# A streaming encoder layer on eight cores: the order of the setup, of the weight traffic in the first pass, and of the last pass

## The chip, the cores and the metric

The kernel runs on the 8 cores of one Trainium2 chip, each core with its own program instance and no traffic between them. Every core has TensorE (PE, the matmul array), VectorE (DVE), ScalarE (ACT), GpSimd (POOL), SyncE (SP, which here only starts DMAs) and 16 DMA engines shared by its queues. The metric is the device time of the slowest core, in microseconds; the runs of the kernel before have a median of 3444.28 us.

## The reference

One layer is computed for 8 prompts of 8192 positions (one prompt per core) and for 32 sample streams of 32 positions (four streams per core, 128 rows). D is 1024, the two branches are 512 wide, the FFN 2816.

```python
h = rmsnorm(x, g_mix)
z = h @ w_in + b_in                       # a_lin, a_gate, u, v, gate a, gate b
g_a, g_b = sigmoid(z[ga]), sigmoid(z[gb])
glu = a_lin * sigmoid(a_gate)
yc  = depthwise_causal(concat(conv_hist, glu), w_dw, b_dw)       # 31 taps
y_a = silu(layernorm(yc)) @ w_a_out + b_a_out
vn  = layernorm(v)
y_b = (u * spatial_gating(vn, w_s, b_s)) @ w_b_out               # 128x128 lower triangle
x   = x + (g_a * y_a + g_b * y_b) @ w_o
h2  = rmsnorm(x, g_ffn)
x   = x + (silu(h2 @ w_ffn_in[:F]) * (h2 @ w_ffn_in[F:])) @ w_ffn_out
y   = rmsnorm(x, g_final)
```

Beside y, the last 30 GLU rows of each stream and the normalised v rows of the sample streams are returned.

## The kernel before

A prompt is cut into 16 pieces of 512 positions. A pass (variable t, 0 to 15) does the whole layer for one piece; pass 0 also carries the 128 sample rows (called S), so its matmuls come in pairs, 512 and 128 columns wide. Weights don't fit on the chip: they are cut into 29 stages of at most 1 MB in bf16 and stream through a ring of four slots (`ring`). The list LOADS holds the order of all stage loads. Before pass 0 there are a_gate, a_lin, v and u for piece 0; a pass then loads ga0, ga1, gb0, gb1, a_gate and a_lin (of the next piece), a_out, b_out, u (next piece), wo0, wo1, v (next piece), fi0 to fi10, fo00 to fo12. The last pass has no next piece, so a_gate, a_lin, u and v drop out.

The first time a stage is needed, GpSimd loads it from the float32 weights `wts` with a cast to bf16 (`cast_in`, L1341), and SyncE writes the slot back to the DRAM scratch `wscr` (`write_back`, L1430). Each later time SyncE loads it from there (`ring_in`, L1437). Both wait until TensorE has read what the slot held (`slot_read`, L422), and a slot that was cast is reused only when its write-back is done. SyncE goes through LOADS in order (L1461): for a cast stage it waits for the cast to land and starts the write-back, for another it starts the reload. Loads of x stand between them at fixed places: the rows for the next statistics (`load_stat`, xst), the transposed x (`load_xT`, 2 MB), and, behind a_out, the residual rows xa, whose wait is for the store of the previous output from the same tile (d_y).

Each engine has a program of its own with an order written out by hand, and semaphores between them. PSUM has eight banks that are given out in the order of the list `order` (L316 to L350): a group takes the bank of the group eight places before it and waits until that one has been evacuated (`take_bank`, L490).

Setup: ScalarE squares the eight 128-row blocks of transposed x of piece 0 and S into two buffers sq0, and waits before block k for the add of block k-1 (L877). VectorE adds them up (L1152), behind the identity copy and `diagonals(1)`, a 31x128x128 diagonal tile for the conv on TensorE. The identity comes from GpSimd, behind its wait for input block 1 and its first cast. ScalarE then starts six loads of vectors broadcast over the partitions (bvin, gffb, gfb, gvb, bvb, bsb; L882 to L887). TensorE sums over partitions (rs0), ScalarE takes the root, VectorE the reciprocal of all 640 columns and makes hT, prompt and sample block by block. TensorE starts with three gate groups for prompt and sample side by side, then the fourth, lin, v, three of the four conv channel blocks as matmuls with diagonal weights (L653), and u. VectorE waits for all vector loads (L1167) before its GLU (L1046). It does the fourth conv block tap by tap (`conv_to`), 60 of 62 steps, before it turns the row sums of w_s into the tile cst (L1193), which frees a PSUM bank that the last u group needs.

In a pass TensorE does ga (8 groups), gb 0 to 3, transposes of the conv result (`conv_rows`, yt), gb 4 to 7, gate of the next piece, the spatial gating (`spatial`, sgu), transposes back (`conv_channels`, sa), lin, a_out and b_out (ao, bo), u, wo, then v of the next piece between transposes of the new h (`to_hT`), the FFN (fg, fu, 22 pairs) and two halves of the output (fo0, fo1). VectorE makes the statistics of yt, GpSimd the root (`conv_root`, L1370), ScalarE the normalised rows yctm (`conv_norm`, L846) and the silu (L858). VectorE spreads the 124 conv steps of the next pass over its free time; the last ones alternate with `norm3` (L1128), which finishes the output rows of the pass before, and GpSimd stores these (`store_y`, L1381) before it does conv_root. `first_ffn` (L615) starts the first FFN group of passes 1 to 15 with three tiles of hT, and pass 0 waits for all five tiles (L734).

## Time and profile before

| what | us |
|---|---|
| median of 3 runs | 3444.28 |
| lowest and highest run | 3441.57, 3457.39 |
| the profiled execution | 3469.31 |
| its span on the slowest core (core 2) | 3467.7 |
| spans of die 0 (cores 0 to 3) | 3455.6, 3458.0, 3467.7, 3458.4 |
| spans of die 1 (cores 4 to 7) | 3426.0, 3433.9, 3437.0, 3430.7 |
| TensorE busy on core 2 | 3336.7 |
| VectorE busy | 2480.1 |
| ScalarE busy | 1017.5 |

The span runs from the first to the last instruction of a core; the profiled execution's own time is 1.6 us longer. A busy time says how long an engine had an instruction in work. The granted clock is TensorE's, as a share of 2.4 GHz. The idle time of an engine matters only if the chain of work that ends last goes through it.

### The profile page before, as it was taken

Reading aid. Unit: us, or ns where it says so; the run is one execution under the profiler, and the core shown is the slowest. Engines: PE = TensorE matmul, PEld = TensorE weight load, DVE = VectorE, ACT = ScalarE, POOL = GpSimd, SP = SyncE. Lnnn points to the kernel's source line nnn. Section 1 sums busy time; section 2 is a strip of 40 time slices with the busy share of each in tenths; the row PEclk is TensorE's granted clock in tenths of the full one; section 3 lists DMA queues with packets and bytes.
Section 4 is the critical chain, followed back from the end, with each engine's and each line's share of the span. In section 5 each row is a group of like instructions: output and inputs, shape, how many; then the busy total and the mean of one; then the engine's idle time right before and its main releaser. Section 6 shows DMA issues by size and latency. Waiting matters only on the chain.

```text
span 3467.7 us, 51151 instructions; the slowest of 8 cores (3426.0 to 3467.7 us)
## 1 busy us (share of the span) xinstructions
PE 3336.7 (96%) x16586; PEld 1577.8 (45%) x16918; DVE 2480.1 (72%) x4038; ACT 1017.5 (29%) x1661; POOL 195.5 (6%) x281
## 2 busy tenths in 40 slices
PE   4879999999999999999999999999999999999999
PEld 2535444444444444444444444444444444444443
DVE  5557667786777778777677877767787776778622
ACT  2322141332324133232413323241332324132221
POOL 0000100101010010101001010100101010010100
PEclk9989999999999999999999999999999999999987
DMA  9799964645556464555646455564645545454432
GB/s 223 141 230 206 229 223 162 223 172 203 195 165 221 161 225 171 203 195 164 216 162 229 171 203 195 162 219 162 229 171 204 194 166 217 163 190 155 179 122 103
DMA packets 114754, 652.36 MB, mean 188 GB/s; under 512 B 17088, under 2 KB 17344, under 8 KB 57280
## 3 DMA queue, kind: packets, MB, share of 16 engines
q1 hardware_dynamic: 96960, 585.11, 49.4%
q0 software_dynamic: 16672, 61.87, 8.2%
q8 instruction: 143, 2.34, 0.3%
q10 hardware_dynamic: 864, 2.10, 0.2%
q14 instruction: 115, 0.94, 0.1%
HBM read 614.35 MB, written 64.56 MB: 196 GB/s over the span
## 4 chain that ended last, share of the span: by engine, by line
PE 83%; issue 5%; DMA 4%; DVE 4%; ACT 2%; POOL 1%; DVEq 0%; SPq 0%; ACTq 0%; POOLq 0%
PE ps L504 51%; PE ps L761 16%; PE ps L721 6%; PE ps L707 3%; PE ps L702 3%; DMA ring<-wts 2%; DMA ring<-wscr 1%; DMA bsb<-b_s 1%; PE ps L621 1%; DVE hT L1102 1%; PE ps L530 1%; PE ps L611 1%; POOL se L1364 1%; ACT yctm L851 1%; ACT hT L826 1%
## 5 line engine op out<-in xcount | busy, mean ns | idle before, releaser
L504 PE MATMUL ps<-hT,ring 128*128 128x512 bf16 (+1 forms) x9410 | 2017.0, 373 | 30.3 <-DMA ring<-wscr 6.9
L504 PEld LDWEIGHTS ps<-hT,ring 128*128 128x128 bf16 x9624 | 922.2, 98 | 1093.7 <-issue 83.5
L1009 DVE SCALAR_TENSOR_TENSOR acc<-gl,vcol,acc 128x512 f32<-128x512 bf16 x1769 | 1212.9, 747 | 0.2 <-issue 0.2
L761 PE MATMUL ps<-ring,RR 128*128 128x512 bf16 x2709 | 601.8, 381 | 4.6 <-DMA ring<-wts 1.3
L956 ACT ACTIVATE sgt<-ps 128x512 bf16<-128x512 f32 (+1 forms) x374 | 214.7, 578 | 850.2 <-PE ps L504 825.4
L761 PEld LDWEIGHTS ps<-ring,RR 128*128 128x128 bf16 x2772 | 272.0, 98 | 331.7 <-issue 15.7
L1286 DVE TENSOR_TENSOR RR<-ps,sgt 128x512 bf16<-128x512 f32 (+1 forms) x374 | 249.3, 667 | 208.6 <-PE ps L504 176.5
L772 ACT ACTIVATE RR<-ps,vcol 128x512 bf16<-128x512 f32 (+1 forms) x340 | 223.3, 669 | 248.7 <-PE ps L504 247.1
L721 PE MATMUL ps<-ring,hT 128*128 128x512 bf16 x1024 | 229.2, 382 | 5.1 <-DVE hT L1258 2.0
L821 ACT ACTIVATE junk<-xa 128x1024 bf16<-128x1024 f32 x61 | 64.2, 1053 | 549.2 <-DVE xa L1309 549.2
L1111 DVE TENSOR_TENSOR xa<-ps,xa 128x512 f32<-128x512 f32 x130 | 89.6, 690 | 161.1 <-PE ps L721 161.1
L1295 DVE TENSOR_TENSOR xa<-ps,xa 128x512 f32<-128x512 f32 x65 | 44.7, 687 | 198.3 <-PE ps L761 198.3
L721 PEld LDWEIGHTS ps<-ring,hT 128*128 128x128 bf16 x1040 | 102.0, 98 | 130.2 <-issue 16.4
L530 PE MATMUL ps<-ring,hT 128*128 128x512 bf16 x504 | 123.1, 389 | 27.2 <-DMA ring<-wscr 15.3
L772 ACT ACTIVATE usb<-ps,vcol 128x512 bf16<-128x512 f32 x68 | 45.1, 668 | 343.8 <-PE ps L504 343.8
L702 PE MATMUL ps<-ycsb,ring 128*128 128x512 bf16 (+1 forms) x527 | 134.0, 371 | 5.0 <-ACT ycsb L864 4.1
L707 PE MATMUL ps<-usb,ring 128*128 128x512 bf16 (+1 forms) x543 | 135.1, 371 | 0.2 <-issue 0.2
L808 ACT ACTIVATE junk<-xa 128x1024 bf16<-128x1024 f32 x65 | 68.7, 1057 | 176.6 <-DVE xa L1111 176.6
L1124 DVE SCALAR_TENSOR_TENSOR htm<-xa,rs_,gffb 128x1024 bf16<-128x1024 f32 x65 | 83.5, 1284 | 43.8 <-PE ps L600 35.3
L1364 POOL TENSOR_SCALAR se<-ss 128x1 f32<-128x1 f32 x61 | 48.1, 788 | 1010.3 <-ACT junk L821 1010.2
L1248 DVE SCALAR_TENSOR_TENSOR t<-ps,vcol,RR 128x512 bf16<-128x512 f32 (+1 forms) x136 | 98.3, 723 | 6.0 <-PE ps L702 4.3
L1253 DVE TENSOR_TENSOR t<-ps,RR 128x512 bf16<-128x512 f32 (+1 forms) x136 | 89.6, 659 | 2.8 <-PE ps L707 1.0
(127 smaller groups left out, 1805.1 us busy)
## 6 DMA issues: line engine op xcount, KB each, us to landing
ring<-wscr SPq DMA_DIRECT2D x405, 1024.0 KB, 5.9
xa<-xp SPq DMA_DIRECT2D x64, 512.0 KB, 10.1
xst<-xp SPq DMA_DIRECT2D x60, 512.0 KB, 8.5
xT<-xt SPq DMA_DIRECT2D x15, 2048.0 KB, 14.7
yp<-xa POOLq DMA_DIRECT2D x60, 512.0 KB, 7.4
ring<-wts POOLq DMA_DIRECT2D x27, 1024.0 KB, 17.0
wscr<-ring SPq DMA_DIRECT2D x27, 1024.0 KB, 11.9
ring<-wscr SPq DMA_DIRECT2D x30, 768.0 KB, 5.2
```

What stands on the lines that cost most here:

```text
L504: ins = pe.matmul(psf(b, width(m)), lhsT=W[:, kc, w0:w0 + 128], rhs=h[:, kc, cols(m)], start=(kc == 0), stop=(kc == 7))
L530: ins = pe.matmul(psf(b), lhsT=h[:, kc, tcol(m, i)], rhs=W[:, kc, :], start=(kc == 0), stop=(kc == 7))
L702: ins = pe.matmul(psf(b, width(m)), lhsT=Wa[:, kc, c * 128:(c + 1) * 128], rhs=sa[:, kc, cols(m)], start=(kc == 0), stop=(kc == 3))
L707: ins = pe.matmul(psf(b, width(m)), lhsT=Wb[:, kc, c * 128:(c + 1) * 128], rhs=ybin[:, kc, cols(m)], start=(kc == 0), stop=(kc == 3))
L721: ins = pe.matmul(psf(b), lhsT=h_now[:, kc, tcol(m, i)], rhs=W[:, kc, :], start=(kc == 0), stop=(kc == 7))
L761: ins = pe.matmul(psf(b), lhsT=RR[:, j, tcol(m, i)], rhs=W[:, kk, :], start=(j == 0), stop=(j == NJ - 1))
L772: act.activation(out=out, in_=psf(bank(stage, m, i), width(m)), func=func, bias=bias).then_inc(ev_[stage], 1)
L956: act.activation(out=sgt[:, n % 2, 0:width(m)], in_=psf(bank("fg", m, 2 * s + jj), width(m)), func=AF.Silu).then_inc(ev_["fg"], 1)
L1009: dve.scalar_tensor_tensor(out=dst, in0=src, scalar=w, in1=a, op0=ALU.mult, op1=ALU.add).then_inc(sig, 1)
L1111: dve.tensor_tensor(out=xa[:, k, h * 512:(h + 1) * 512], in0=psf(bank("wo", m, 2 * i + h)), in1=xa[:, k, h * 512:(h + 1) * 512], op=ALU.ad ...
L1248: dve.scalar_tensor_tensor(out=t1[:, tb, 0:T], in0=psf(bank("ao", m, c), T), scalar=col("b_a_out", c), in1=RR[:, c, cols(m)], op0=ALU.add, ...
L1286: dve.tensor_tensor(out=RR[:, j, cols(m)], in0=psf(bank("fu", m, j), T), in1=sgt[:, n % 2, 0:T], op=ALU.mult).then_inc(ev_["fu"], 1)
```

## The change

Six edits. Setup: the identity is made before GpSimd waits for input; a Sqrt in front loads ScalarE's table; squares run one add further ahead; the reciprocal, hT and the gate groups are done for the prompt first and for S after it; diagonals(3) moves behind the first v tile; cst comes after 30 conv steps. First pass: a write-back whose next load is a reload is put behind that reload (stages gb1, b_out, wo1 and the last one, fo12); the first FFN group of pass 0 is done like in the other passes. Last pass: the transposes yt move ahead of gb, six gb groups go before the spatial gating and two behind the transposes sa; norm3 and the stores move behind the conv statistics and conv_root; eight more conv steps go before the last adds of pass 14; the first four FFN groups are done for three tiles, then, behind the transposes of the fourth tile, for that tile.

```diff
@@ order of the PSUM banks
-        order += [("gate", m, i) for i in range(4) for m in ITERS[0]]
+        order += [("gate", m, i) for m in ITERS[0] for i in range(4)]
...
+            else:
+                order += yt_keys(t)
+                order += [("gb", m, i) for m in M for i in range(6)]
+                order += sgu_keys(t)
+                order += sa_keys(t)
+                order += [("gb", m, i) for m in M for i in range(6, 8)]
...
+            else:
+                order += [("hT2", t, i) for i in range(3)]
+                order += [(st, t, j) for j in range(2) for st in ("fg", "fu")]
+                order += [("hT2", t, 3)]
@@ TensorE
+            def last_tiles(t):
+                W = weights(t, "fi0")
+                for i in range(3):
+                    to_hT(t, i)
+                four = [("fg", 0, 0), ("fu", 0, 256), ("fg", 1, 128), ("fu", 1, 384)]
+                banks = []
+                for a, n in ((0, 3), (3, 1)):
+                    if a == 3:
+                        to_hT(t, 3)
+                    pe.wait_ge(ev_["hT2"], cnt("hT2", t, a + n - 1))
+                    for x, (stage, j, w0) in enumerate(four):
+                        if a == 0:
+                            banks.append(take_bank(stage, t, j))
+                        for kc in range(8):
+                            ins = pe.matmul(ps[:, banks[x], a * 128:(a + n) * 128],
...
+            banks = [take_bank("gate", 0, i) for i in range(4)]
             for kc in range(8):
                 pe.wait_ge(s_h, h_value(0, kc))
-                for m, i in three:
...
+            for i in range(4):
+                project("gate", S, i, W, i * 128, first=(i == 0))
...
-            pe.wait_ge(c_dg, 3)
             pe.wait_ge(ev_["lin"], cnt("lin", 0, 3))
             for cc in DG:
+                pe.wait_ge(c_dg, cc)
...
+                else:
+                    conv_rows(t)
+                    gb_groups(t, 0)
+                    W = weights(t, "gb1")
+                    for i in range(4):
+                        if i == 2:
+                            spatial(t)
+                            conv_channels(t)
+                        project("gb", t, 4 + i, W, i * 128)
...
-                            if t > 0 and s == 0 and jj == 0:
+                            if s == 0 and jj == 0 and m != S:
                                 first_ffn(m, W)
@@ ScalarE
+            act.activation(out=se[:, 0, 4:5], in_=epst[:], func=AF.Sqrt)
...
-                    act.wait_ge(s_add0, k - 1)
+                    act.wait_ge(s_add0, max(1, k - 2))
...
+                else:
+                    conv_norm(t)
+                    gb_sigmoid(t, 4)
+                    gb_sigmoid(t, 5)
+                    conv_silu(t)
+                    gb_sigmoid(t, 6)
+                    gb_sigmoid(t, 7)
@@ VectorE
-            dve.wait_ge(ev_["rs0"], 2)
-            dve.reciprocal(out=rsb[:], in_=rsb[:]).then_inc(s_rsb0, 1)
+            dve.wait_ge(ev_["rs0"], 1)
+            dve.reciprocal(out=rsb[:, 0:512], in_=rsb[:, 0:512]).then_inc(s_rsb0, 1)
...
+            dve.wait_ge(ev_["rs0"], 2)
+            dve.reciprocal(out=rsb[:, 512:640], in_=rsb[:, 512:640]).then_inc(s_rsb0, 1)
+            dve.wait_ge(s_rsb0, 2)
+            for k in range(8):
                 dve.scalar_tensor_tensor(out=hT[0][:, k, 512:640], in0=xts_sb[:, k, :],
...
             diagonals(2)
-            diagonals(3)
...
-            for m, i in tiles(0):
+            for j, (m, i) in enumerate(tiles(0)):
                 v_stats(m, i)
                 v_root(m, i)
+                if j == 0:
+                    diagonals(3)
...
-            conv_to(0, 60)
+            conv_to(0, 30)
...
+                if not more:
+                    conv_to(t, len(TAPS[t]))
                 if t > 0:
                     for j, x in enumerate(tiles(t - 1)):
                         conv_to(t, 112 + 3 * j)
-                        norm3(*x)
+                        if more:
+                            norm3(*x)
                 conv_to(t, len(TAPS[t]))
...
                 conv_shift(t)
+                if not more:
+                    for x in tiles(t - 1):
+                        norm3(*x)
...
-                conv_to(t + 1, 106)
+                conv_to(t + 1, 106 if t + 1 < LAST else 114)
@@ GpSimd
             pool.wait_ge(c_mem, 6)
-            pool.wait_ge(d_x0[1], 16)
-            cast_in(0)
             pool.affine_select(out=ident_f[:], in_=ones_f[:], pattern=[[-1, 128]],
...
+            pool.wait_ge(d_x0[1], 16)
+            cast_in(0)
...
                 for x in tiles(t - 1):
                     root3(*x)
+                if t == LAST:
+                    conv_root(t)
                 for x in tiles(t - 1):
                     store_y(*x)
-                conv_root(t)
+                if t < LAST:
+                    conv_root(t)
@@ SyncE
-                if g <= CAST_LAST and is_cast(g):
+                back = g <= CAST_LAST and is_cast(g)
+                if back and is_cast(g + 1):
                     write_back(g)
-                else:
+                elif not back:
                     ring_in(g)
+                    if g - 1 <= CAST_LAST and is_cast(g - 1):
+                        write_back(g - 1)
```

## Rows read from the trace of the kernel before

**Rows 1.** The page, its first part: busy us, share of the span, instructions.
```profile
PE 3336.7 (96%) x16586; PEld 1577.8 (45%) x16918; DVE 2480.1 (72%) x4038; ACT 1017.5 (29%) x1661; POOL 195.5 (6%) x281
```

**Rows 2.** View of all cores: span, mean granted clock of TensorE.
```profile
core 2: 3467.7 us, clock 0.982
```

**Rows 3.** Waits of TensorE, 0 to 450 us: us in total, times, longest.
```profile
PE ps L630 <- DVE acc L1152: 29.1, 1, 29.1
PE ps L530 <- DMA ring<-wscr: 15.3, 1, 15.3
PE ps L530 <- DVE gl L1046: 11.0, 1, 11.0
PE ps L504 <- DMA ring<-wscr: 6.9, 2, 4.5
PE ps L504 <- DVE cst L1193: 6.3, 1, 6.3
...
PE ps L504 <- ACT hT L826: 2.6, 1, 2.6
PE ps L721 <- DMA ring<-wts: 1.9, 1, 1.9
```

**Rows 4.** Waits of TensorE, 700 to 3240 us.
```profile
PE ps L621 <- ACT hT L826: 5.3, 13, 0.7
```

**Rows 5.** Timeline of TensorE, last pass: start, us, ..., idle before and its releaser.
```profile
3244.91 20.88 PE L504 MATMUL ps<-hT,ring 128*128 128x512 bf16 x94
3265.63 1.06 PE L552 MATMUL ps<-ident_b,ycsb 128*128 128x128 bf16 x16
...
3282.55 1.76 PE L702 MATMUL ps<-ycsb,ring 128*128 128x512 bf16 x4 [4.07 <-ACT ycsb L864]
...
3300.24 16.96 PE L721 MATMUL ps<-ring,hT 128*128 128x512 bf16 x63 [2.03 <-DVE hT L1258]
```

**Rows 6.** Windows: five engines' busy, clock, DMA, GB/s; core 2, then core 0.
```profile
20.00:67.00 47.00, 22.69 (x130) 12.04 (x132) 24.56 (x24) 11.43 (x25) 0.63 (x1) 0.93 0.98 227
...
3300.00:3468.00 168.00, 157.11 (x620) 66.92 (x632) 38.26 (x62) 33.68 (x62) 0.00 (x0) 0.80 0.31 114
...
60.00:370.00 310.00, 285.84 (x1618) 145.98 (x1616) 169.84 (x347) 86.27 (x161) 20.83 (x28) 0.79 0.84 188
3300.00:3456.00 156.00, 143.88 (x692) 65.98 (x690) 51.92 (x86) 33.65 (x62) 0.00 (x0) 0.98 0.35 125
```

**Rows 7.** Chain that ended last, 0 to 420 us: start, us, what.
```profile
30.00 37.52 DMA bsb<-b_s
...
198.85 12.15 DMA ring<-wts
...
213.96 29.86 DMA ring<-wscr
...
401.71 10.52 DMA ring<-wscr
```

**Rows 8.** Timelines of ScalarE and VectorE in the setup.
```profile
19.43 0.63 ACT L878 ACTIVATE ycsb<-xT 128x512 f32<-128x512 f32 x1 [1.09 <-DVE acc L1152]
...
12.38 4.29 DVE L1014 TENSOR_TENSOR xa<-ident_b,vcol 128x3968 bf16<-128x3968 bf16 x1
```

**Rows 9.** Last pass: line L1131; timelines of VectorE, GpSimd, SyncE.
```profile
L1131 DVE SCALAR_TENSOR_TENSOR xa<-xa,rs_,gfb x4: 1276/1276/1277, 3249.8 to 3259.3; 128x1024 f32<-128x1024 f32 x4
...
3271.80 0.17 DVE L1092 SCALAR_TENSOR_TENSOR lnb<-mv,lr 128x4 f32<-128x4 f32 x1 [1.77 <-POOL lr L1378]
...
3261.14 0.53 POOL L1385 DMA_DIRECT2D yp<-xa  x1 [2.64 <-DVE xa L1131]
...
3269.49 0.33 SPq L1489 DMA_DIRECT2D xa<-xp  x1
```

**Rows 10.** Timeline of TensorE on core 4.
```profile
229.26 3.57 PE L530 MATMUL ps<-ring,hT 128*128 128x512 bf16 x8 [4.41 <-DMA ring<-wscr]
...
399.55 23.55 PE L504 MATMUL ps<-hT,ring 128*128 128x512 bf16 x94 [4.50 <-DMA ring<-wscr]
```

More of the change, by code:

```diff
@@ L343, in build_program @@
             order += [("wo", m, 2 * i + h) for m, i in tiles(t) for h in range(2)]
-            order += after_wo(t)
-            for s in range(11):
+            if more:
+                order += after_wo(t)
+            else:
+                order += [("hT2", t, i) for i in range(3)]
+                order += [(st, t, j) for j in range(2) for st in ("fg", "fu")]
+                order += [("hT2", t, 3)]
+            for s in range(0 if more else 1, 11):
                 for m in M:
@@ L454, in h_value @@
         def h_value(m, k):
-            return 2 * (k + 1) if m == 0 else H_BASE[m] + k + 1
+            return {0: 0, S: 8}.get(m, H_BASE.get(m)) + k + 1
         TAPS = {t: [] for t in range(NIT)}
@@ L502, in project @@
                     if first:
[L503 removed]
+                        pe.wait_ge(s_h, h_value(m, kc))
                     ins = pe.matmul(psf(b, width(m)), lhsT=W[:, kc, w0:w0 + 128],
@@ L632, in tensor_program @@
             W = weights(-1, "a_gate")
-            three = [(m, i) for i in range(3) for m in ITERS[0]]
-            banks = {x: take_bank("gate", *x) for x in three}
+            banks = [take_bank("gate", 0, i) for i in range(4)]
             for kc in range(8):
                 pe.wait_ge(s_h, h_value(0, kc))
-                for m, i in three:
-                    ins = pe.matmul(psf(banks[m, i], width(m)), lhsT=W[:, kc, i * 128:i * 128 + 128],
-                                    rhs=hT[0][:, kc, cols(m)], start=(kc == 0), stop=(kc == 7))
+                for i in range(4):
+                    ins = pe.matmul(psf(banks[i]), lhsT=W[:, kc, i * 128:i * 128 + 128],
+                                    rhs=hT[0][:, kc, 0:TP], start=(kc == 0), stop=(kc == 7))
                     if kc == 7:
                         ins.then_inc(pe_["gate"], 1)
-            for m in ITERS[0]:
-                project("gate", m, 3, W, 384)
+            for i in range(4):
+                project("gate", S, i, W, i * 128, first=(i == 0))
             lin_groups(0)
@@ L726, in tensor_program @@
                     W = weights(t, "v")
-                for stage, m, i in after_wo(t):
+                for stage, m, i in after_wo(t) if more else []:
                     if stage == "v":
@@ L733, in tensor_program @@
                 T2 = tiles(t)
-                if t == 0:
-                    pe.wait_ge(ev_["hT2"], cnt("hT2", *T2[-1]))
+                if not more:
+                    last_tiles(t)
                 for s in range(11):
                     W = weights(t, "fi%d" % s)
+                    if s == 0 and not more:
+                        continue
                     for m in M:
                         for jj in range(2):
-                            if t > 0 and s == 0 and jj == 0:
+                            if s == 0 and jj == 0 and m != S:
                                 first_ffn(m, W)
                             else:
+                                if s == 0 and jj == 0:
+                                    pe.wait_ge(ev_["hT2"], cnt("hT2", S, 0))
                                 project("fg", m, 2 * s + jj, W, jj * 128)
@@ L775, in gate_sigmoids @@
             def gate_sigmoids(t, chunks):
-                for i in chunks:
-                    for m in ITERS[t]:
+                for m in ITERS[t]:
+                    for i in chunks:
                         gated("gate", m, i, RR[:, 16 + i, cols(m)], AF.Sigmoid, col("b_in", 4 + i))
@@ L924, in scalar_program @@
                         gb_sigmoid(m, c)
-                for c in range(4, 8):
-                    gb_sigmoid(M[0], c)
-                conv_norm(t)
-                for m in M[1:]:
+                if more:
                     for c in range(4, 8):
-                        gb_sigmoid(m, c)
-                if more:
+                        gb_sigmoid(M[0], c)
+                    conv_norm(t)
+                    for m in M[1:]:
+                        for c in range(4, 8):
+                            gb_sigmoid(m, c)
                     gate_sigmoids(t + 1, range(4))
-                conv_silu(t)
-                if more:
+                    conv_silu(t)
                     u_rows(t + 1)
+                else:
+                    conv_norm(t)
+                    gb_sigmoid(t, 4)
+                    gb_sigmoid(t, 5)
+                    conv_silu(t)
+                    gb_sigmoid(t, 6)
+                    gb_sigmoid(t, 7)
                 for m, i in T2:
@@ L1204, in vector_program @@
                         conv_to(t, 112 + 3 * j)
-                        norm3(*x)
+                        if more:
+                            norm3(*x)
                 conv_to(t, len(TAPS[t]))
@@ L1210, in vector_program @@
                 conv_shift(t)
+                if not more:
+                    for x in tiles(t - 1):
+                        norm3(*x)
                 if t == 0:
```

31 lines of the change are left out of this document (16 added, 15 removed).

## The prediction

> **What bounds the kernel now.** The page comes first. TensorE is busy for 96% of the span [rows 1], so time can only come from its pauses and from stretches in which it runs slowly. The view of all cores follows, because the metric is the slowest one: core 2 has 3467.7 us at a mean granted clock of 0.982 [rows 2]. Then the waits of TensorE, by stretch. In the first 450 us they add up to some 90 us [rows 3]: 29.1 before the first matmul, then 11.0 for the GLU on VectorE, 6.3 for the cst tile, 6.9 for two ring loads (2.4 for u, 4.5 for ga0 of the second pass), 1.9 for wo1, 15.3 for v, 2.6 for hT. Between 700 and 3240 us nearly nothing is left (5.3 us in 13 times) [rows 4], so nothing in the thirteen passes there can pay. The last pass has pauses again [rows 5]: 4.07 us before a_out, 2.03 before wo. The windows say how fast TensorE ran: core 2 has a granted clock of 0.80 from 3300 us to its end, core 0 has 0.79 from 60 to 370 us instead [rows 6], both between the levels 0.50 (1.2 GHz) and 1.00 (2.4 GHz). The chain of waits names what ends the early pauses, mostly DMAs [rows 7].
>
> **A, squares and the first gate groups.** The step of the squares loop is 1.92 us (0.63 + 0.29 of work and 1.09 waiting for the add) and VectorE's diagonals(1) holds it up until 16.6 (12.38 + 4.29) [rows 8]. Letting ScalarE run one add further ahead brings the step near the add itself, about 1.0 us: six steps save 5.5. The identity and so diagonals(1) no longer wait for ScalarE's input and the first cast, which is worth up to 3.7 more. The Sqrt table is loaded in the shadow of the input loads. The first matmul thus comes about 9 us earlier. Prompt columns ahead of sample columns save a few more before the gates; the lin groups end well over 10 us earlier. But then TensorE meets the same wall: VectorE's GLU waits for bsb, the last vector load, issued at 30.00 and landing 37.52 us later, 1.6 us before the v groups start after their 11.0 us wait [rows 3, 7]. So only the shift of that landing counts. ScalarE issues the vector loads behind its squares, hence 9 us earlier, but the DMA engines are 0.98 busy from 20 to 67 us [rows 6], and what the loads get early they take from casts. Bounds: 0 and 9. I take 6.5, nearer to 9: the large transfers behind them (xT of pass 1, issued once hT is there) move forward too.
> By the Trainium skill (DMA: Bandwidth & Descriptors, Issuing engines are not separate DMA queues) transfers started by different engines run interleaved on the same 16 engines; taken strictly with the 0.98, the landing would move by 0 and A would be worth nothing. That is rival 1.
>
> **B, cst after 30 taps instead of 60, diagonals(3) behind the first v tile.** diagonals(3) adds 4.3 us [rows 8] to VectorE ahead of the taps, and 30 steps fewer ahead of cst take off some 14, so cst is written some 9 us earlier and the 6.3 us wait of the last u group goes [rows 3]. Its diag is read by the third cv group, over 13 us after the first v tile, so the 4.3 us are hidden; its make_h comes 4 us later where 20 are spare. After a pause eight 128x512 matmuls took 3.57 us [rows 10] against 1.8 at the rate of the last pass (20.88 us for 94) [rows 5], so each pause that goes gives 1.8 more. B: 8.1; bounds 3 and 8.5.
>
> **C, write-backs behind reloads, around v.** SyncE issues v's reload at 213.96, because the write-back of wo1 ahead of it waits for that cast, issued at 198.85 and landing 12.15 later [rows 7]; the slot was free at about 198.5. In the new order SyncE passes two xst loads, xT (2 MB) and v, then the write-back: v is issued at about 203. It is still behind the same 4 MB in its queue (wo0's write-back, xst, xT) with wo1's cast beside them. Before, 5 MB of that queue needed from 211.1 to 243.8, 32.8 us; from 200.5 the same gives 233.3. Four MB more beside wo1's cast will delay it by some 4 us (to 215), and TensorE then has 17.4 us of wo until 233: v starts at 233.5 instead of 244.06. u's reload likewise no longer stands behind b_out's write-back, but its 2.4 us only turn into a longer wait for wo1. C: 10.5, and 1.8 for the clock. Bounds: 5 (wo1's cast lands 10 later) and 19.6 (no wait left between ao and v: 2.4 + 1.9 + 15.3).
>
> **D, end of the first pass.** ga0's reload was issued at 401.71, right behind the last cast's write-back, and landed 10.52 later, 4.5 us after TensorE was ready [rows 3, 7]. It now goes ahead of that write-back, but while the last cast is still in flight, and 1 MB costs that cast some 4 us. I take 2 of bounds 0 and 4.5. **E**: the first ffn group of pass 0 now starts with three tiles and leaves the sample tile for later: 2.2 of the 2.6 us of [rows 3]; bounds 0 and 2.6. Passes 1 to 14 have the same order as before: 0.
>
> **F, last pass.** The transposes move ahead of gb. With 8 of the 12 groups of 20.88 us the ga groups end at 3258.8 instead of transposes at 3265.6 [rows 5]; VectorE has the taps ready, since eight of them were put ahead of fo1's adds and norm3 (4 x 1.28) behind the statistics. lnb follows the transposes by 6.2 us (3265.63 to 3271.80) [rows 5, 9]: 3265.0. conv_norm, gb 4 and 5, sgu, the second transposes and silu then end at about 3276, sgu's VectorE part at 3277, and a_out could start at 3277 instead of 3282.55. But norm3 now ends at 3270 instead of 3260.6, the four stores follow it, SyncE's xa loads wait for the stores and b_out's reload stands behind these on SyncE. The last store was issued at 3261.14 and the last xa load, which waits for it, at 3269.49 [rows 9]; now the store goes at 3270.3, the xa load at 3275 to 3278.7, and b_out lands 5 us behind, at 3280 to 3284. a_out waits for b_out. I take 3281, 1.5 us gained. The FFN split gives nothing, because its first matmuls wait for the third tile on ScalarE as before, and puts one tile's transposes, 0.7 us, behind them instead of ahead. F: 0.8; bounds +4 (slower) and -5.
>
> **The sum** for core 2: 6.5 + 8.1 + 12.3 + 2 + 2.2 + 0.8 = 31.9. I take off 2 for DMA backlog that an earlier TensorE meets in the FFN stages. That 2 comes from core 4, which started v at 229.26, 14.8 us before core 2, and ga0 of pass 1 at 399.55, 12.9 us before [rows 10]. So 30 from 3469.3 us: 3439.3 for the profiled execution. The runs shown have a median of 3444.28. The 25 us between are about what core 2 lost at its end: 157.1 us busy there at 0.80 [rows 6] would be some 30 shorter at 1.00. A core slowed early, like core 0, has no cst wait to lose and little at D: 6.5 + 7 (of C) + 2.2 + 0.8, 16.5. Either kind may be the slowest; the mean of 30 and 16.5 is 23, so about **3421 us**.
>
> **Rivals.** (1) The vector loads land no earlier: A is 0, the rest stays, about 17 us gained, 3427. For it: the DMA share of 0.98; against it: they were issued last, and move as a whole.
> (2) The first pass is bound by its casts: what B, C and E bring is waited for again at the last casts or at ga0. Then about 10 us are left (A in part and D), 3434. For it: D's waits are on DMA already; against it: core 4.
> (3) Slower: in the last pass a_out waits for b_out until 3284 or longer, TensorE pauses 8 us at one go, restarts at 0.50 and then gets 0.81 for the rest, as core 2 did before. The price is the 28 to 30 us of [rows 6] and 3 of wait; it decides the sign once it exceeds the 23 gained: 3421 + 28 + 3 = 3452. For it: cores 2 and 0 show that 0.8 follows pauses at different places, and the stall is new. Against it: core 0 had the same pauses in its last pass and kept full clock.
> By the Trainium skill (TensorE: Matmul & The Clock Gate, Part 1) three cores of a die in dense matmuls take the die to 13/16 of the clock. The 0.8 stretches agree with that figure. If it held throughout, all passes would be slow and shorter pauses would only make it likelier; core 2 spent the passes between at full clock, so I leave it inside rival 3.
> (4) The reload of v gains nothing since xT stands ahead of it (C near 5) while all else holds: 3427, inside the forecast's range.
>
> **How the numbers follow.** Forecast 0.60 (with rival 4), its own range 3408 to 3430; rival 1 0.15, rival 2 0.16, rival 3 0.09. Below 3408 all waits of C and F would have to go. The range that holds 8 in 10: 3403 to 3442. This measurement can tell about 0.5%, 17 us, from no change. Faster by more (below 3427): nearly all of the forecast, half of rival 1: 0.67. Within: the rest of rivals 1 and 2, most of 3: 0.28. Slower: 0.05.
>
> **What would show it.** A: the waits of TensorE start with about 20 us instead of 29.1, and bsb lands near 61. B: no wait on cst. C: v's reload issued near 203, its wait under 3 us, wo1's wait larger than 1.9. D: ga0's wait half. E: first ffn matmuls with 384 columns in pass 0. F: a_out waits for a ring load, and starts near 3281 less the 30 of before. The forecast is wrong if v's wait stays above 8 us, if ga0 of pass 1 starts less than 15 us earlier on cores at full clock, or if the last pass ends later than it does now relative to its ga groups.

## The result: 10 us gained, where 23 were forecast

The changed kernel takes 3439.70 us (median of 21 runs; the kernel before, in the same runs, 3449.83). The ratio is 0.9971, with an interval of 0.9961 to 0.9980. The forecast was 3421 us from 3444, a ratio of 0.993. Times well above both, up to 4071 us, belong to executions in which a whole die ran at a lower clock; the ratios leave them out.

The view of all cores of the changed kernel (span, mean granted clock), which answers to [rows 2]:
```profile
core 2: 3426.9 us, clock 0.991
...
core 4: 3438.9 us, clock 0.986
```
Core 2, on which the sum was made, lost 40.8 us. Of these 16.9 are in its last pass (222.8 us before, 205.9 now), which ran at a granted clock of 0.80 from 3300 us on before and at full speed now.

The slowest core is now core 4. It spent 2843.5 us in passes 1 to 14, where core 0 spent 2829.8. Its granted clock falls to 0.81 once in each of these passes, for 4 to 8 us, 75 us in all. One of these stretches, core 4 (five engines' busy time, clock, DMA share, GB/s):
```profile
1015.00:1019.50 4.50, 4.50 (x19) 1.85 (x18) 4.50 (x7) 1.58 (x3) 0.53 (x1) 0.81 1.08 310
```
75 us at 0.81 instead of 1.00 cost some 14 us (an estimate), which is the whole difference from core 0. Core 5 has the same stretches, cores 6 and 7 have eleven over the whole span. No other kept trace has one in each pass, neither that of the kernel before nor that of any experiment, so whether the change or the chip brings them stays open. In the 14 executions of the changed kernel that the ratio counts, the mean clock of core 5 is 0.987 to 0.992, and that of cores 0 to 3 is 0.990 to 0.994.

One table says where the time went. Each figure is a median over the 8 cores, in us from the start of the span, read from TensorE's timelines. "Control" is the kernel before, run again beside e6 to e8.

| start of | before | control | after |
|---|---|---|---|
| first v group | 67.8 | 67.3 | 58.6 |
| first transposes (yt) | 148.2 | 148.2 | 130.5 |
| first a_out | 179.2 | 177.4 | 163.8 |
| first wo | 211.0 | 208.7 | 202.9 |
| v of the second pass | 240.1 | 239.0 | 222.2 |
| ga of the second pass | 408.6 | 407.9 | 386.5 |
| last pass, ga to the end (cores at full clock) | 196.0 to 199.4 | 195.3 to 199.7 | 202.5 to 207.0 |

The first pass thus gained 22 us on the median core, about as forecast (29 for core 2, some 15 for a core like core 0). Passes 1 to 14, for which 0 was forecast, took 2834.7 us instead of 2830.0, mostly by the clock just shown. And the last pass, in which 0.8 was to be gained, lost about 9. How far such a figure can be trusted: in the runs of e1 to e3, on another chip, the first pass of the changed kernel ended at 392.6 to 393.4 and not at 386.5, while the starts up to the transposes agree within 1 us in most runs. At v of the second pass a difference of under 3 us between chips, and at ga one of under 7, thus says little.

The waits of TensorE on core 2 of the changed kernel, 0 to 450 us (total, times, longest), answer to [rows 3]; the last four lines are those of 3190 to 3450 us:
```profile
PE ps L662 <- DVE acc L1201: 21.3, 1, 21.3
PE ps L759 <- DMA ring<-wts: 15.6, 1, 15.6
PE ps L540 <- DVE gl L1095: 9.4, 1, 9.4
...
PE ps L610 <- ACT vg L884: 2.9, 1, 2.9
PE ps L514 <- DMA ring<-wscr: 2.8, 2, 1.9
...
PE ps L740 <- DMA ring<-wscr: 13.7, 1, 13.7
PE ps L640 <- ACT hT L868: 3.5, 2, 2.2
PE ps L759 <- DVE hT L1318: 2.0, 1, 2.0
PE ps L610 <- DVE htm L1173: 1.7, 1, 1.7
```
The waits for v (15.3) and for cst (6.3) are gone. The wait for wo1 (L759, a cast by GpSimd's queue) grew from 1.9 to 15.6. In the last pass there is a new one, 13.7 for b_out, and the split FFN (L640) waits twice for a tile.

The chain of waits of the changed kernel, core 2, last pass (start, us, what), shows how the 13.7 come about:
```profile
3242.32 3.68 DVE xa L1180 x3
...
3246.55 7.18 DMA yp<-xa
3253.79 0.33 SPq L1555
3254.21 10.62 DMA ring<-wscr
3264.83 0.45 issue
3265.28 1.86 PE ps L740 x4
```
Read it upwards. a_out at 3265.28 waited for b_out's reload, which took 10.62 us. Its issue at 3254.21 stood behind SyncE's last xa load, that behind the last store (7.18), and that behind norm3 (L1180). The DMA view of the same core, 3235 to 3270 us (40 slices of 0.875 us: busy tenths, then GB/s), shows what was there to be used meanwhile:
```profile
DMA  0000000000594999998999799998999898997940
GB/s 0 0 0 0 0 0 0 0 0 0 220 379 192 393 309 229 295 309 342 393 332 215 155 257 346 290 239 262 262 346 309 272 225 234 365 328 290 440 187 0
```
For the first 8.75 us no DMA engine moves anything; then stores, xa loads and reloads come all at once. That is a blocked queue and not a lack of bandwidth.

The windows of core 2 (five engines' busy time, clock, DMA share, GB/s) of the kernel before:
```profile
70.00:150.00 80.00, 73.33 (x485) 40.03 (x492) 50.63 (x117) 28.21 (x54) 5.43 (x7) 0.93 0.80 145
150.00:220.00 70.00, 62.13 (x381) 32.08 (x387) 37.91 (x85) 22.18 (x37) 5.06 (x7) 0.95 0.88 206
220.00:300.00 80.00, 58.66 (x373) 31.12 (x378) 43.03 (x80) 24.07 (x47) 4.99 (x7) 0.85 0.85 212
```
and of the changed one:
```profile
70.00:150.00 80.00, 77.39 (x578) 44.37 (x577) 53.62 (x116) 35.22 (x68) 6.22 (x8) 1.00 0.99 182
150.00:220.00 70.00, 49.40 (x269) 23.74 (x268) 33.08 (x73) 13.39 (x22) 2.14 (x3) 0.85 0.98 254
220.00:300.00 80.00, 76.83 (x541) 42.66 (x540) 56.63 (x104) 27.73 (x54) 6.42 (x9) 0.98 0.93 192
```
The DMA share between 70 and 220 us rose from 0.80 and 0.88 to 0.99 and 0.98. I read this so: an earlier TensorE frees weight slots earlier and so fills the gaps in the transfers, and hardly any gaps are left to fill.

### The profile page after: what moved, and what is told of

It is laid out like the page before. It is cut to its first block, busy times and chain, and to the rows that moved or that the text cites. A ratio compares the mean times of both kernels' runs of the same rounds, so it can differ in the third digit from the quotient of the medians.

```text
span 3438.9 us, 51565 instructions; the slowest of 8 cores (3410.3 to 3438.9 us)
## 1 busy us (share of the span) xinstructions
PE 3341.4 (97%) x16950; PEld 1576.6 (46%) x16950; DVE 2479.0 (72%) x4039; ACT 1017.3 (30%) x1663; POOL 184.8 (5%) x281
## 4 chain that ended last, share of the span: by engine, by line
PE 88%; DMA 7%; issue 2%; DVE 2%; ACT 1%; SPq 0%; DVEq 0%; POOL 0%; ACTq 0%; POOLq 0%
PE ps L514 55%; PE ps L803 16%; PE ps L759 7%; PE ps L740 3%; PE ps L745 3%; DMA ring<-wts 3%; DMA xst<-xp 2%; DMA wscr<-ring 1%; PE ps L653 1%; PE ps L540 1%; ACT hT L868 1%; PE ps L621 1%; DMA ring<-wscr 0%; PE ps L585 0%; PE ps L562 0%
## 5 line engine op out<-in xcount | busy, mean ns | idle before, releaser
L759 PE MATMUL ps<-ring,hT 128*128 128x512 bf16 x1040 | 230.7, 383 | 19.1 <-DMA ring<-wts 15.6
L759 PEld LDWEIGHTS ps<-ring,hT 128*128 128x128 bf16 x1040 | 102.4, 99 | 145.2 <-issue 27.1
L540 PE MATMUL ps<-ring,hT 128*128 128x512 bf16 x520 | 123.8, 383 | 10.8 <-DVE gl L1095 10.8
L1291 DVE SCALAR_TENSOR_TENSOR ps<-ps,vcol,cst 128x512 f32<-128x512 f32 x64 | 48.1, 752 | 77.1 <-PE ps L585 77.1
L1424 POOL TENSOR_SCALAR se<-ss 128x1 f32<-128x1 f32 x61 | 40.0, 655 | 1009.9 <-ACT junk L863 1009.9
```

Of the source, the lines that this page charges most:

```text
L540: ins = pe.matmul(psf(b), lhsT=h[:, kc, tcol(m, i)], rhs=W[:, kc, :], start=(kc == 0), stop=(kc == 7))
L759: ins = pe.matmul(psf(b), lhsT=h_now[:, kc, tcol(m, i)], rhs=W[:, kc, :], start=(kc == 0), stop=(kc == 7))
```

## Experiments

The theory after the two traces: (1) the last pass loses 9 us, most by b_out's reload behind stores and xa loads, some by the FFN split; (2) in the first pass the new order of write-backs moved a wait from v to wo1 and gained nothing; A and B gained all. The rivals stand in the expectations. Where no interval is given, the executions are too few to compare totals, and only stages are compared, each from one trace.

**e1_lastold.** The last pass' order of before, all else changed:
```diff
-                order += yt_keys(t)
-                order += [("gb", m, i) for m in M for i in range(6)]
+                order += [("gb", m, i) for i in range(4) for m in M]
+                order += yt_keys(t)
+                order += [("gb", m, i) for m in M for i in range(4, 8)]
...
-                if not more:
-                    for x in tiles(t - 1):
-                        norm3(*x)
```


> The changed kernel with the last pass exactly as before (transposes behind gb 0 to 3, norm3 and stores ahead of the conv statistics, no FFN split); setup and first pass as changed. Theory 1 (the last pass as changed costs what the first pass gains): from the start of the last pass's ga groups to the end of the core it takes 196 to 197 us again, as the cores at full clock did before, instead of 202.5 to 207 in the changed kernel, and the time falls by 9 us against the changed kernel, to about 20 us under the kernel before (ratio 0.994). Theory 2 (the last pass is not the cause, the steady passes are, by clock stretches of 0.81): this segment changes but the time stays within 3 us of the changed kernel's.

Measured: ratio 0.9934 (0.9906 to 0.9961). The last pass takes 195.3 to 200.2 us again. The part of the change that was left is worth 0.66%, 23 us, and the new last pass took away about a third of that: 7.5 us by the medians of the stage (198.1 against 205.6). The ratios differ by more, 13 us; passes 1 to 14, which are the same here, take 2828.8 us against the 2834.7 of the changed kernel's trace, so a part of the 13 can be the clock.

**e2_bout_first.** In the last pass alone, SyncE's four xa loads go behind the reload of wo0, and so behind b_out's:
```diff
-                if t >= 0 and name == "a_out":
+                if t >= 0 and name == ("a_out" if t < LAST else "wo0"):
                     for i in range(4):
```


> The changed kernel with one condition in SyncE's program changed: in the last pass the four xa loads, which wait for the stores of the pass before, stand behind the reload of wo0 instead of behind that of a_out, so b_out's and wo0's reloads pass them. Theory 1 (b_out's reload is late because it stands behind loads that wait for stores): TensorE's wait for it, 9.9 to 13.7 us, goes; a_out starts 34 to 36 us after the pass's first ga group instead of 40.5 to 44.2 (before: 37.6 to 38.3), and the segment from ga to the end falls from about 205.5 to 198. Theory 2 (the order of transposes, gb and silu itself is late): another wait of 4 us or more stands there, on VectorE's sgu or ScalarE's silu, and a_out starts no earlier than 38.

Measured: ratio 0.9908 (0.9878 to 0.9938). Waits of TensorE in e2's last pass, core 2 (3190 to 3450 us):
```profile
PE ps L640 <- ACT hT L868: 3.5, 2, 2.2
PE ps L759 <- DVE hT L1318: 2.1, 1, 2.1
PE ps L610 <- DVE htm L1173: 1.7, 1, 1.7
PE ps L740 <- DVE usb L1296: 1.5, 1, 1.5
```
Of the 13.7 us 1.5 are left, now on VectorE's gated rows. From ga to a_out it takes 32.0 us on every core, against 37.6 to 38.3 before and 40.5 to 44.2 in the changed kernel, and the last pass 191.8 to 193.4. The reloads of its SyncE between 3225 and 3262 us, core 2 (view of the ring's tiles):
```profile
L1509 SPq DMA_DIRECT2D ring<-wscr x4: 319/320/320, 3227.7 to 3249.3; - x4
DMA to landing us min/median/max: 4.7/5.1/6.4
```
Four go out by 3249.3, each within 4.7 to 6.4 us, in the time in which the changed kernel's SyncE stood still. So the new order of the last pass is worth 6 us up to a_out, and it lay hidden under a stall that cost 8 to 12.

**e3_nosplit.** The first FFN groups of the last pass as in the other passes:
```diff
-                order += [("hT2", t, i) for i in range(3)]
-                order += [(st, t, j) for j in range(2) for st in ("fg", "fu")]
-                order += [("hT2", t, 3)]
+                order += after_wo(t)
```


> The changed kernel with the FFN split of the last pass undone (all four tiles transposed first, then the first group with three and one tile as in the other passes); everything else as changed. If the split costs what the waits of the two traces say (1.3 us for the fourth tile's hT, 0.6 us of transposes and a slow restart), the stretch from the first wo matmul to the last output half is 114.3 to 115.9 us again instead of 118.0 to 119.7, so 3 to 4 us less. If the split is neutral (0.7 us, as predicted), it is 117 or more.

Measured: from wo to the last output groups 114.3 to 119.8 us, median 117.5, against 118.0 to 119.7, median 119.1. The two longest, 118.9 and 119.8, are those of cores 4 and 5, which had a clock of 0.82 from 3370 to 3420 us. The other six take 114.3 to 117.8, median 116.7, each less than any core of the changed kernel. Timeline of TensorE, e2 (which has the split), core 2:
```profile
3296.57 7.04 PE L640 MATMUL ps<-hT,ring 128*128 128x384 bf16 x32 [2.23 <-ACT hT L868]
3303.45 0.61 PE L610 MATMUL ps<-ident_b,htm 128*128 128x128 bf16 x8
3305.32 1.95 PE L640 MATMUL ps<-hT,ring 128*128 128x128 bf16 x32 [1.26 <-ACT hT L868]
```
and e8 (without it), core 0:
```profile
3287.71 3.55 PE L651 MATMUL ps<-hT,ring 128*128 128x384 bf16 x16 [0.30 <-ACT hT L862]
3291.08 19.18 PE L512 MATMUL ps<-hT,ring 128*128 128x512 bf16 x88
```
With the split, all four groups first do the three tiles, and they are done before the fourth tile comes out of ScalarE: a second pause of 1.26. Four groups of 16 matmuls, where the old way has one such group and three of 8, are 24 matmuls more, and the narrow ones take 61 ns each (1.95 / 32).

**e4_late_x.** SyncE loads x of the third pass (two xst, one xT) behind fi0's place in the first pass and no longer between wo1 and v:
```diff
-                if t >= 0 and name == "wo1" and t + 2 < NIT:
+                if t >= 0 and name == ("wo1" if t else "fi0") and t + 2 < NIT:
                     load_stat(sp, t + 2, 0)
```


> The changed kernel with the loads of x for pass 2 (two of 512 KB and one of 2 MB) moved on SyncE in pass 0 from behind wo1's place to behind fi0's, so that they no longer run beside the cast of wo1 and ahead of v's reload. Theory 1 (wo1's cast is starved by 4 MB of traffic that the new order starts early): TensorE's wait before wo, 3.9 to 17.3 us with a median of about 12, falls under 6 us, and v of pass 1 starts 5 to 8 us earlier (before 216 in the median core instead of 222). Whether pass 1 then starts earlier as well tells if the casts of the FFN stages bound the first pass: if they do, the first ga group of pass 1 stays within 2 us of 386.5; if they don't, it starts near 380.

Measured: wo at 201.3, v at 220.3 and ga of the second pass at 388.5. e1, e2 and e3, on the same chip with the first pass of the changed kernel, have 205.2 to 208.6, 224.3 to 227.8 and 392.6 to 393.4. (The upper values are e3's, in which two cores had a clock of 0.81 from 46 us on.) So some 4 us at each, a little less than the 5 to 8 expected at v. The wait for wo1 is 9.6 on core 0 and 4.3 on core 4, not under 6 everywhere.

**e5_before** is the control of the table above (v 67.3, cst waits of 7.2 and 6.1 on cores 0 and 4).

> The kernel before, unchanged, once with a profile, as the yardstick for the stages of the other kernels on the same chip. Expected: TensorE's start of the v groups in the setup at 67 to 69 us, of the first transposes at 148 to 150, of a_out at 177 to 181, of wo at 208 to 212, of v for piece 1 at 229 to 244, of pass 1 at 400 to 413, and 196 us from the last pass's ga to the end, on cores at full clock.

**e6_wb_old.** SyncE's order of before, on the changed kernel:
```diff
-                back = g <= CAST_LAST and is_cast(g)
-                if back and is_cast(g + 1):
+                if g <= CAST_LAST and is_cast(g):
                     write_back(g)
-                elif not back:
+                else:
                     ring_in(g)
-                    if g - 1 <= CAST_LAST and is_cast(g - 1):
-                        write_back(g - 1)
```


> The changed kernel with SyncE's old order: each cast stage is written back at its own place in the list, ahead of the reload that follows. Theory 1 (the new order only moves the wait from v to wo1, since the same bytes go through the same DMA engines): v of piece 1 starts within 3 us of the changed kernel's (222 in its median core), with a wait of 4 to 15 us before v again and under 5 before wo. Theory 2 (it is worth the 10 us that was predicted): v starts at 230 or later. At the start of pass 1 the old order costs 0 to 4 us more for ga0's reload.

Measured: wo starts at 194.3 instead of 202.9, v at 222.0 instead of 222.2, ga of the second pass at 386.9 instead of 386.5. The waits of TensorE of e6, core 0, 0 to 450 us:
```profile
PE ps L514 <- DMA ring<-wscr: 10.7, 3, 4.6
PE ps L540 <- DMA ring<-wscr: 9.0, 1, 9.0
```
v (L540) is waited for again, and wo1 isn't. With either order v of the second pass starts at the same time, as far as two chips can tell: step C is worth nothing to be seen there. (The record of the changed kernel is of another chip; e8, on e6's chip and with e4's 4 us in it, has v at 219.6 and ga at 383.9, which puts the changed kernel at some 224 and 388 there, no better than e6.) The DMA engines were busy 0.98 between 150 and 220 us with the new order, and here the order of the transfers only decided who waits. The chain of waits of the changed kernel, core 2, has the cast of wo1 (start, us to landing), which answers to the second line of [rows 7]:
```profile
183.07 22.17 DMA ring<-wts
```
By the Trainium skill (DMA: Bandwidth & Descriptors, Issuing engines are not separate DMA queues) transfers of GpSimd's queue and of SyncE's interleave on the same engines. The trace agrees: wo1's cast landed 12.15 us after its issue before and 22.17 after the change, in which v's reload no longer waits for it.

**e7_rows_first.** ScalarE issues the vector loads ahead of the third square instead of behind the eighth:
```diff
+                if k == 2:
+                    act.dma_start(out=bvin[:], in_=b_v.partition_broadcast(128)).then_inc(d_row, 16)
...
```


> The changed kernel with the six vector loads started by ScalarE ahead of its third square instead of behind the last, some 7 us earlier. Theory 1 (the landing of the last vector load is the wall of the setup, and moves with its start): the v groups start at 51 to 55 instead of 58.6. Theory 2 (the DMA engines are full until then, so the landing is fixed by bytes): the v groups start at 57 to 60, and the casts or xT land later.

Measured, against e6 on the same chip, which has the same setup: v at 49.6 instead of 58.9. But the transposes are only 1.2 earlier (129.5), v of the second pass 3.8 (218.2) and its ga 4.8 (382.1). The v groups did hang on bsb's landing, which is now at 42.1 in the median core instead of 57.3, and no longer what they wait for. Most of the 9 us then turn up in a new wait of 5.8 (core 0; 8.5 on core 1) for ScalarE's ycsb, at the end of the conv. The chain of waits of e7, core 0, names what stands before it:
```profile
57.65 35.60 DMA xst<-xp
...
94.54 0.58 ACT ycsb L947
95.12 0.14 issue
95.26 33.45 PE ps L514 x232
```
In ScalarE's program the squares of the second pass' rows (`x_square`) stand ahead of ycsb, and their load xst lands at 93.3. In the changed kernel the same load lands at 95.6 (core 0), and TensorE comes to that group at 96.0 and does not wait. So a gain ahead of this point is stopped by one load and by the order of ScalarE's program, and not by the total of the transfers alone; no run here moves that load or the squares.

**e10_cst60.** Step B undone alone:
```diff
-            conv_to(0, 30)
+            conv_to(0, 60)
```


> Changed kernel with cst written after 60 taps again instead of 30 (the main part of step B undone, alone). If step B was sized right, a wait of TensorE for cst of 6 to 7 us comes back, the transposes of the first pass start 7 to 8.5 us later than the changed kernel's 130.5, at about 138. Whether it is still seen at the second pass tells where the first pass is bound: if transfers bind it, the waits for wo1 or v shrink by as much and ga of the second pass stays within 3 us of 386.5; if TensorE's own pauses bind it, ga comes 7 to 8 us later, at about 394.

Measured on cores 0 to 3 (cores 4 to 7 were granted 0.967 to 0.974): a wait for cst of 10.7 us (core 0), transposes at 143.2 to 145.6, median 143.3, which is 13 later than after the change, v of the second pass at a median of 229.1 (7 later) and ga at 398.2 (12 later). e11, on the same chip and with some 4 us of A undone, has 134.7, 223.4 and 393.0, against which it is 9, 6 and 5. So at the transposes B was worth more than the 8.1 I gave it, and unlike C it reaches the second pass, with some 5 us or more. It also shows A without B: 5 us at the transposes (143.3 against 148.2), where the two together are worth 17.7.

**e11_sq_old.** One part of step A undone alone, the wait of the squares:
```diff
-                    act.wait_ge(s_add0, max(1, k - 2))
+                    act.wait_ge(s_add0, k - 1)
```


> Changed kernel in which ScalarE waits for the previous add before each square again (k-1 instead of k-2): one part of step A undone, alone. Step A gave 5.5 of its some 9 us to this wait. If so, the vector loads are issued 5 to 6 us later than in the changed kernel (21.8 becomes 27 or so), bsb lands 5 to 6 us later and the first v group starts at 64 instead of 58.6. Rival: the earlier start comes from the order of prompt and sample columns, from the diagonals and from the table load, and the squares loop is bound by its input loads: then the first v group stays within 2 us of 58.6.

Measured: bsb is issued at 26.5 (core 0) and 27.0 (core 3), v starts at 62.5, 3.9 later, and the transposes at 134.7, 4.2 later; wo and v of the second pass are 1.1 and 1.2 later and ga 6.5, which is within what the chips differ by, so what is left of the 4 us there stays open. Between theory (5 to 6) and rival (under 2), nearer to the theory: in the median core bsb is issued 4.6 later and lands 4.0 later (61.0 against 57.0).

**e8_best.** The edits of e2, e3 and e4 together on the changed kernel.

> The changed kernel with three corrections together: in the last pass the xa loads behind wo0's reload, no FFN split, and in pass 0 the x loads of pass 2 behind fi0's place. If the three effects add (12 us in the last pass, 3 from the split, 0 to 4 in the first pass), the time is 14 to 18 us under the changed kernel, at a ratio of 0.987 to 0.991 to the kernel before; the segment from the last pass's ga to the end is 188 to 191. If the x loads only push the wait to the FFN casts, the ratio is that of the run with b_out first, 0.991, less the 3 us of the split.

Measured: ratio 0.9890 (0.9872 to 0.9908). The last pass takes 188.0 to 191.2 us, with 114.3 to 117.5 from wo to the last output groups (median 115.9); e2, with the split, has 117.9 to 119.7 (median 119.4). So the split costs 3.5 us by these two, 2.7 by e1 and e2 on one chip (116.8 and 119.4), and 2.4 by e3. ga of the second pass is at 383.9. This version beats both kernels: 38 us below the one before, 28 below the changed one.

**e9_best_rows** and **e12_best_wb.** e9 is e8 with the edit of e7; e12 is e9 with the edit of e6.

> The three edits of e8_best together with that of e7_rows_first: vector loads ahead of the third square, the last pass with the xa loads behind wo0's reload and without the FFN split, and xst and xT of the third pass issued later. If the first pass is limited by the total of its transfers, as my present theory says, the edit of e7 brings 1 to 3 us at the start of the second pass on top of e8 (ga at about 381 to 383 against 383.9), and the ratio is 0.988 to 0.989, hardly to be told from e8's 0.989. If it is limited by when the vector rows land (the rival), the 9 us that the rows come earlier are kept: ga at 375 and a ratio of 0.986 to 0.987.

Measured, e9: ratio 0.9924 (0.9909 to 0.9939), so nothing more than e8 has and rather less (they ran on different chips, each against the kernel before on its own). v starts at 50.1, 8.3 before e8's, but wo at 202.9 and ga of the second pass at 388.9, 2.5 and 5.0 behind e8's. The chip may be in these; but of the 8 us nothing is to be seen at wo, and e7's wait for ycsb is back (5.8 on core 0, 6.6 on cores 2 and 4).

> e9_best_rows with SyncE's order of write-backs and reloads as in the kernel before. e6 found that order worth nothing in the first pass while x of the third pass (2.5 MB) was loaded there. Theory (total of the transfers binds): again nothing, v of the second pass within 2 us of e9's, and a wait for v where e9 has one for wo1. Rival: with the x of the third pass out of the way the reload of v now pays for being early, and e9 has v of the second pass 4 us or more ahead of this kernel.

Measured, e12: v of the second pass at 218.7, 3.5 ahead of e9, and ga at 400.5, 11.6 behind it. Neither expectation held. Waits of TensorE, e12, core 4, 215 to 410 us:
```profile
PE ps L512 <- DMA ring<-wts: 10.1, 4, 4.0
PE ps L512 <- DMA ring<-wscr: 4.2, 1, 4.2
PE ps L797 <- DMA ring<-wts: 3.9, 2, 2.8
```
The loss is in the first pass' FFN: its weights come late one after another, in the stage into which e4's edit had put x of the third pass (3 MB: two loads of 512 KB and one of 2 MB). What e6 found for the changed kernel, an order worth nothing, doesn't hold for this one, then. On core 4 SyncE issues that x at 221.64 instead of 209.04, and GpSimd's casts wait eleven times for write-backs, 106.2 us in all, instead of seven times and 68.3. Which of the transfers begins this I haven't isolated; it stays open.

## Why the prediction missed

Its direction was right and its size less than half (10 of 23 us). The 3439.3 that it gives for the profiled execution is close to the 3440.43 measured only by luck: it was core 2 less 30, and core 2 lost 40.8 while core 4 became the slowest. By its own steps:

**A** (6.5 for the landing of the vector loads). Mechanism right. The first matmul waits 21.3 instead of 29.1, and v starts 9.2 earlier, the upper bound; bsb landed at 56.5 on core 2, where I had 61. I had given rival 1 a chance of 0.15 because the DMA engines are busy there; the landing follows the issue all the same, one for one in e11 (4.0 for 4.6) and twofold in e7 (15.2 for 7.6). What I didn't see is that so early a gain uncovers the waits behind it: without B it is 5 us at the transposes (e10), and 9 us more at v are 1 us there (e7).

**B** (8.1). Right in place, too small. e10 gives 13 us at the transposes and 5 to 12 at ga of the second pass. The wait was 6.3 in a TensorE that reached it late; in the changed kernel, which reaches it 9 us earlier, cst after 60 taps would be waited for 10.7. A wait has to be sized at the time at which the *changed* kernel arrives. A and B together brought 17.7 at the transposes (14.6 forecast).

**C** (12.3 with its clock). The step that failed in the first pass. v's reload did go out earlier, its wait did go, and "wo1's wait larger than 1.9" stands among its signs. But I let the cast lose some 4 us where it lost 10, and e6 shows nothing for the whole step at v, outside its bounds of 5 and 19.6. My working moved 5 MB of SyncE's queue forward and took off 4 us for the cast. That the total of all queues was what counted, with the DMA share at 0.98, is my reading of it and not shown: e4 and e12 show that an order can be worth 4 us and 12 us there. **Rival 4** (C near 5) has the right step, but C fell below it, and by the cast of wo1.

**D** and **E** (2 and 2.2). ga of the second pass waits 0.9 us on core 2 (0 on core 4, 2.9 on core 0) instead of 4.5, and the 2.6 for hT is down to 0.3. From v to ga the median core takes 164.3 instead of 168.5 us, which is the 4.2 of both. But e6 takes 164.9 with the old order of write-backs, so D's share, by the order, is small, and E's, or the smaller backlog of casts, is the rest; no run here undoes E alone.

In all the first pass gained 25.5 us on core 2 (412.5 to 387.0; 29 forecast) and 8.4 on core 4 (399.6 to 391.2; some 15 forecast). On core 2 the transposes came 20.5 us earlier, 6 more than forecast, and that made up for half of what C was short of. The prediction names less than 15 us there as a sign of being wrong, and a longer last pass as another; both came.

**F** (0.8 gained) is the step that failed most: the last pass is 9 us slower, outside its own bound of +4. That is 10 of the 13 us missing. Of the rest I can't say how much the clock of core 4 in passes 1 to 14 took (some 14 us in the profiled execution), a term that the sum has at 0. F has two terms:
- b_out's reload. I had the blocked queue (norm3, stores, xa loads, then b_out) and its a_out waiting for a ring load. What was mis-sized: I let b_out land 5 us after its issue, and it took 10.62, with four stores, four xa loads and the next reloads on the engines. Core 2 went from ga to a_out in 44.2 us instead of 37.6, 6.6 later; the working had 1.5 earlier. The issue was where I had put it: 33.2 us after the start of ga (3254.21 less 3221.03), and the working had 30 to 34 (3275 to 3278.7 less 3244.9). The landing of 5 holds where the queue isn't blocked, as e2's 4.7 to 6.4 show. So the landing is the term, and I had also taken the issue at its early end.
- The split. I priced it at one tile's transposes, 0.7; the runs give 2.4 to 3.5, for the second pause and the added matmuls.

**Rival 3** (slower, 3452) had the right place and sign of the last pass. Its price was wrong: the stall cost about what it lasted, and no core kept a lower clock to its end: all eight take 202.5 to 207.0 us for the last pass.

**Rival 2** (3434) comes close to the measured 0.9971 of 3444, but not by its mechanism: the gains weren't waited for again in the first pass, they were lost in the last one. Part of its claim is seen only later. The DMA view of core 2, 0 to 385 us, before:
```profile
DMA packets 19166, 76.90 MB, mean 200 GB/s; under 512 B 4324, under 2 KB 4580, under 8 KB 15170
```
and after:
```profile
DMA packets 20277, 82.48 MB, mean 214 GB/s; under 512 B 4433, under 2 KB 4689, under 8 KB 15895
```
The first pass now has the DMA engines busy nearly throughout, and a further gain at the start is swallowed in part (e7, some 4 of 9 us left) or more (e9, on another chip). In e7 the place is known, the load of xst, and it is one transfer rather than their total.

## What to carry to other kernels

When an instruction is moved later (norm3), follow every queue to its end: store, load behind the store, and the weights behind that load on the same issuing engine; and price a transfer that comes out of a blocked queue at the time of all that is released with it (here 10.6 us instead of 5). A stretch with idle DMA engines just ahead of a wait for a DMA says that the order of issue is to be mended (one line took away 12 us of wait). In a stretch with a DMA share near 1 a new order may only move the wait to another load (e6), or gain 4 us (e4), or lose 12 (e12), and has to be measured. Size each removed wait at the time at which the changed kernel gets there, and follow a gain to the next wait of each engine in turn: 9 us at the first v were 1 us at the transposes, because ScalarE waited there for a load of its own.

## What I had not expected of the hardware

- A transfer's landing depends on its company by a factor of two. The page of the changed kernel, part 6 (count, KB each, median us from issue to landing; the second line is the casts, another kind of transfer and all in the first pass):
```profile
ring<-wscr SPq DMA_DIRECT2D x405, 1024.0 KB, 5.0
...
ring<-wts POOLq DMA_DIRECT2D x27, 1024.0 KB, 18.4
```
b_out's reload in the last pass took 10.62 instead of the median 5.0, beside four stores and four loads of 512 KB; wo1's cast took 22.17 instead of the 12.15 of before.
- A pause of 13.7 us in the last pass left no lasting mark on the clock: a_out's first four matmuls took 1.86 us, the later fours 1.03.
- Small loads issued last into engines busy at 0.98 still moved with their issue: bsb landed at 57.0 in the median core instead of 66.2, and at 42.1 in e7. Timeline of ScalarE's queue, changed kernel, core 2 (before, [rows 7], it was issued at 30.00):
```profile
22.77 0.61 ACTq L930 DMA_DIRECT2D bsb<-b_s  x1
```
